# Eight conditioning segments summed by VectorE instead of by TensorE and GpSimd

### Which function is being tuned?

```python
cond = jax.nn.silu(c)                                   # (1, 1024)
for i in range(DEPTH):                                  # 2 layers
    mod = cond @ ada_w[i] + ada_b[i]                    # (1, 6144): six segments of 1024
    sh_m, sc_m, g_m, sh_f, sc_f, g_f = [t[:, None, :] for t in jnp.split(mod, 6, axis=-1)]
    hm = _rms(x, norm_mix[i]) * (1.0 + sc_m) + sh_m
    y = _nsa_mixer(hm, ...) if i == 0 else _mla_mixer(hm, pos, ...)
    x = x + g_m * y
    hf = _rms(x, norm_ffn[i]) * (1.0 + sc_f) + sh_f
    a, b = jnp.split(hf @ ffn_w_in[i], 2, axis=-1)      # hidden width 2816
    x = x + g_f * ((jax.nn.silu(a) * b) @ ffn_w_out[i])
```

### What was edited?

Segments 3 and 4 stay on TensorE. The other eight are summed by VectorE: one scalar_tensor_tensor a chunk (accumulator plus chunk times the conditioning column), put between its low parts. Segment 2 is summed in the first attention and output projection; 5 to 10 in the first feed-forward (three chunks a unit, four in two units, then one after each of 13 half slots of the down part); 11 in the second feed-forward. GpSimd clears accumulators, issues the chunk transfers after VectorE's sums, and rotates the queries. The padding rows come by two transfers from a zero block of the identity. VectorE's feed-forward loop is unrolled, and the idle products before the norms become 21 each. The diff, cut to its core:

```diff
 NSEG = 12
 RING = 4
 DOWN_AHEAD = 3
-IDLE_FIRST, IDLE_SECOND = {2: 29, 7: 23, 10: 21}, 5
+IDLE_FIRST, IDLE_SECOND = (21, 21, 21), 5
 IDLE_KEYS = (2, 6, 2)
 ARING = 3
 HALF = 1024
 AQ = D // 4
 EARLY = 2
-POOL_SEGS = (5, 6, 7, 8, 11)
+PAD = 64
+VEC_SEGS = (2, 5, 6, 7, 8, 9, 10, 11)
 ADA_ORDER = (3, 4, 2, 5, 6, 7, 8, 9, 10, 11)
 BLOCKS = D // AQ
...
             def issue_next(a):
                 if a + ARING < NSEG * KD:
-                    if seg_at(a // KD) not in POOL_SEGS:
+                    if seg_at(a // KD) in VEC_SEGS:
+                        pool.wait_ge(acc_summed, chunks_by_dve(a + 1))
+                    else:
                         pool.wait_ge(ada_used, chunks_by_pe(a + 1))
                     issue(a + ARING)
-            def accumulate(seg):
-                acc = acc_of(seg)
-                if seg == NSEG - 1:
-                    pool.wait_ge(ada_red, ada_at(5))
-                link(nc.gpsimd.memset(acc, 0.0))
-                issue_bias(seg)
-                pool.wait_ge(acc_bias, 16 * (POOL_SEGS.index(seg) + 1))
-                for kt in range(KD):
-                    a = seg * KD + kt
-                    n = a - EARLY * KD
-                    chunk = ada_ring[:, n % ARING, :]
-                    pool.wait_ge(ada_landed[n % ARING], 16 * (n // ARING + 1))
-                    link(nc.gpsimd.tensor_scalar(chunk, chunk, cond_b[:, kt, 0:1], 0.0, ALU.mult, ALU.add))
-                    link(nc.gpsimd.tensor_tensor(acc, acc, chunk, ALU.add))
-                    issue_next(a)
-                pool.sem_inc(acc_pool, 1)
-            def supply(seg):
-                issue_bias(seg)
+            def supply(seg, after_fourth=lambda: None):
                 for kt in range(KD):
                     issue_next(place_of(seg) * KD + kt)
-            for seg in (3, 4, 2):
+                    if kt == 3:
+                        after_fourth()
+            def prepare(seg):
+                n = VEC_SEGS.index(seg)
+                layer, s6 = divmod(seg, 6)
+                link(nc.gpsimd.memset(acc[:, n % 4, :], 0.0))
+                if n > 0:
+                    pool.wait_ge(acc_bias, 16 * n)
+                pool.dma_start(acc[0:1, n % 4, :],
+                               ada_b[layer:layer + 1, s6 * D:(s6 + 1) * D]).then_inc(acc_bias, 16)
+            for seg in (3, 4):
+                issue_bias(seg)
                 supply(seg)
-            pool.wait_ge(slot_used, UP0 + 1)
-            for seg in (5, 6, 7, 8):
-                accumulate(seg)
-            pool.wait_ge(ada_red, ada_at(8))
-            link(nc.gpsimd.memset(q1_t[DQ:P], 0.0))
-            nc.gpsimd.memset(k1_t[DQ:P], 0.0).then_inc(pads_zero, 1)
-            pool.wait_ge(pads_zero, 2)
-            supply(9)
+            pool.wait_ge(slot_used, OUT0)
+            prepare(2)
+            prepare(5)
+            supply(2)
+            pool.wait_ge(o_steps, 8)
+            prepare(6)
+            prepare(7)
+            supply(5)
+            supply(6)
+            def prepare_eighth():
+                pool.wait_ge(ada_red, ada_at(2))
+                prepare(8)
+            def prepare_ninth():
+                pool.wait_ge(ada_red, ada_at(5))
+                prepare(9)
+            supply(7, prepare_eighth)
+            def prepare_tenth():
+                pool.wait_ge(ada_red, ada_at(6))
+                prepare(10)
+            supply(8, prepare_ninth)
+            supply(9, prepare_tenth)
+            supply(10)
+            pool.wait_ge(slot_used, IN1)
+            pool.wait_ge(ada_red, ada_at(10))
+            for dst in (q1_t, k1_t):
+                pool.dma_start(dst[DQ:P].rearrange("p h s -> p (h s)").rearrange("p (n z) -> p n z", z=PAD),
+                               ident[DQ:P, 0:PAD].unsqueeze(1).broadcast_to([P - DQ, H * S // PAD, PAD])).then_inc(
+                                   pads_in, 16)
             pool.wait_ge(k_summed, 1)
             for u in range(3):
                 pool.wait_ge(unit_empty_act, count_before(UNIT_EMPTIED, U_QB1 + u + 1, "act"))
                 v = q_tok[:, :, QU * u:QU * u + QU].rearrange("p t (h d) -> p t h d", h=R)
                 link(rotate(nc.gpsimd, link, scratch[:, 512:1024], v[:, :, :, NOPE:DQ], R, q_factors))
                 pool.sem_inc(q_rotated, 1)
-            supply(10)
-            pool.wait_ge(slot_used, UP1 + 1)
-            accumulate(11)
+            pool.wait_ge(scored, 3 * H)
+            prepare(11)
+            supply(11)
...
+            next_sum = [place_of(VEC_SEGS[0]) * KD]
+            def ada_sum(count=1):
+                for _ in range(count):
+                    a = next_sum[0]
+                    place, kt = divmod(a, KD)
+                    seg = seg_at(place)
+                    m = VEC_SEGS.index(seg)
+                    n = a - EARLY * KD
+                    if kt == 0:
+                        dve.wait_ge(acc_bias, 16 * (m + 1))
+                    else:
+                        dve.wait_ge(acc_summed, KD * m + kt)
+                    dve.wait_ge(ada_landed[n % ARING], 16 * (n // ARING + 1))
+                    total = acc[:, m % 4, :]
+                    nc.vector.scalar_tensor_tensor(total, ada_ring[:, n % ARING, :], cond_b[:, kt, 0:1], total,
+                                                   ALU.mult, ALU.add).then_inc(acc_summed, 1)
+                    next_sum[0] += 1
...
                     if n >= 2 * R + 2 and n % R == 2:
                         finish_step(n // R - 2)
-            def feed_forward(up, down, unit0, tp0, at_start=lambda: None, at_end=lambda: None,
-                             at_last=lambda: None):
+            def feed_forward(up, down, unit0, tp0, sums_in, in_unit=lambda u: None):
                 st0 = counts["st"]
-                def unit(u, i=None):
+                def unit(u):
                     for q in range(4):
                         s = up + 4 * u + 4 + q
-                        if q == 2 and (u > 0 or i is not None):
+                        if q == 2 and u > 0:
                             batch = tp0 + u - 1
-                            dve.wait_ge(st_high, at(i, st0 + u, 2))
-                            cols = bass.ds(at(i, (u - 1) * 512, 1024), 512)
+                            dve.wait_ge(st_high, st0 + u)
+                            cols = slice((u - 1) * 512, u * 512)
                             nc.vector.tensor_tensor(hid_lo[:, cols], tp[batch % 2][:],
                                                     hid_hi[:, cols].bitcast(F32),
                                                     ALU.subtract).then_inc(st_ready, 1)
-                        low(s, i)
+                        low(s)
+                        if q < sums_in(u):
+                            ada_sum()
                     for t in range(T):
-                        dve.wait_ge(silu_ready, at(i, silu0 + T * u + t + 1, 2 * T))
+                        dve.wait_ge(silu_ready, silu0 + T * u + t + 1)
                         ins = nc.vector.tensor_tensor(hid[:, u % 2, t, :], silu_a[:, u % 2, t, :],
                                                       lin[2 * ((unit0 + u) % 2) + t][:, HU:2 * HU], ALU.mult)
                     ins.then_inc(unit_empty_dve, 1)
                 silu0 = counts["silu"]
-                for u in range(3):
+                for u in range(FU):
+                    in_unit(u)
                     unit(u)
-                at_start()
-                with dve.Fori(0, (FU - 5) // 2) as i:
-                    unit(3, i)
-                    unit(4, i)
-                at_end()
-                unit(FU - 2)
-                at_last()
-                unit(FU - 1)
                 counts["silu"] = silu0 + T * FU
                 made[0] = down + 4
                 low_to(down + 5)
...
+                if t == 0:
+                    ada_sum()
...
             def between_items(n):
                 compressed_output(n)
+                if n in (22, 27):
+                    ada_sum()
                 if n % R == 1 and R <= n < 5 * R:
                     low_to(OUT0 + n // R)
                         ALU.subtract).then_inc(st_ready, 1)
             output_low(T_O0)
-            low_to(OUT0 + 8)
+            for last, n in ((5, 2), (6, 2), (7, 1), (8, 0)):
+                low_to(OUT0 + last)
+                ada_sum(n)
             modulation(1, 4)
-            ada_biases(2)
+            low_to(OUT0 + 9)
             ada_row(2, 0)
             dve.wait_ge(ada_out, ada_at(2))
             update_x(U_OUT0, 0, 0, (slot_used, OUT0 + 4))
-            low_to(OUT0 + 10)
             update_x(U_OUT0 + 1, 0, 1, (slot_used, OUT0 + 8), 1)
             normalise_x()
             modulated(UP0)
-            feed_forward(UP0, DOWN0, U_UP0, T_HID0, at_end=lambda: ada_row(5, 1), at_last=lambda: ada_columns(6))
-            low_to(DOWN0 + 19)
-            ada_columns(7)
+            def first_sums(u):
+                if u == FU - 2:
+                    ada_row(5, 1)
+                elif u == FU - 1:
```

(135 more changed lines are left out.)

### What did one profiled run look like?

How to read it: one execution, slowest core, us unless ns; L and a number is a source line. 1 busy time by engine, 2 the same in 40 slices (tenths; PEclk the granted TensorE clock), 3 DMA queues, 4 the chain that set the end, 5 groups by cost and what they waited for, 6 DMA issues and landing times. The chain is left out here.

```text
span 762.0 us, 11217 instructions
## 1 busy us (share of the span) xinstructions
PE 717.5 (94%) x4085; PEld 581.2 (76%) x4085; DVE 518.1 (68%) x940; ACT 374.0 (49%) x696; POOL 273.0 (36%) x261
## 2 busy tenths in 40 slices
PE   4799999889999999999999889989999999999997
PEld 2577768678687888878788777868688888878886
DVE  3357687898466796977656887987567885554544
ACT  2255555576336444444432367776356444444431
POOL 7021211000103998979969641520106960000000
PEclk9999999999999999999999999999999999999999
DMA  8997994030563888896866546801846965654521
GB/s 288 355 371 219 359 353 149 1 112 2 189 197 112 262 286 279 254 298 202 288 242 208 156 161 182 312 12 58 283 158 188 284 215 170 187 185 181 171 106 55
DMA packets 93742, 154.05 MB, mean 202 GB/s; under 512 B 6235, under 2 KB 68320, under 8 KB 93696
## 3 DMA queue, kind: packets, MB, share of 16 engines
q1 hardware_dynamic: 80768, 111.24, 44.1%
q0 software_dynamic: 12928, 42.20, 17.4%
HBM read 151.32 MB, written 1.05 MB: 200 GB/s over the span
## 5 line engine op out<-in xcount | busy, mean ns | idle before, releaser
L1079 DVE TENSOR_TENSOR w_lo<-raw,w_hi 128x1024 fp32r<-128x1024 f32 (+3 forms) x198 | 286.3, 1460 | 146.3 <-ACT w_hi L734 145.8
L734 ACT ACTIVATE w_hi<-raw 128x1024 fp32r<-128x1024 f32 (+3 forms) x198 | 201.4, 1024 | 268.8 <-PE lin L1724 244.6
L1722 PE MATMUL lin<-w_hi,st_hi 128*128 128x512 f32 (+2 forms) x568 | 227.9, 401 | 0.1
L1724 PE MATMUL lin<-w_hi,st_lo 128*128 128x512 f32 (+2 forms) x568 | 219.4, 386 | 0.0
L1723 PE MATMUL lin<-w_lo,st_hi 128*128 128x512 f32 (+2 forms) x568 | 218.8, 385 | 0.0
L602 POOL DMA_DIRECT2D ada_ring<-in_ada_w_dram x80 | 45.2, 566 | 258.5 <-PE sc L1845 221.0
L1722 PEld LDWEIGHTS lin<-w_hi,st_hi 128*128 128x128 f32 x568 | 107.5, 189 | 29.1 <-issue 8.5
L1724 PEld LDWEIGHTS lin<-w_hi,st_lo 128*128 128x128 f32 x568 | 107.4, 189 | 21.3
L1723 PEld LDWEIGHTS lin<-w_lo,st_hi 128*128 128x128 f32 x568 | 107.6, 189 | 19.0 <-issue 0.7
L681 POOL TENSOR_TENSOR pool_acc<-pool_acc,ada_ring 128x1024 f32<-128x1024 f32 x40 | 115.6, 2889 | 3.3
L1722 PE MATMUL lin<-w_hi,hid_hi 128*128 128x512 f32 x176 | 69.7, 396 | 0.4 <-DVE hid L1251 0.4
(11 more groups left out here) (262 smaller groups left out, 889.1 us busy)
## 6 DMA issues: line engine op xcount, KB each, us to landing
raw<-in_ffn_w_in_dram SPq DMA_DIRECT2D x88, 512.0 KB, 5.0
ada_ring<-in_ada_w_dram POOLq DMA_DIRECT2D x80, 512.0 KB, 4.8
raw<-in_ffn_w_out_dram SPq DMA_DIRECT2D x22, 1024.0 KB, 5.3
raw<-in_nsa_w_in_dram SPq DMA_DIRECT2D x10, 1024.0 KB, 12.6
ada_first<-in_ada_w_dram SPq DMA_DIRECT2D x8, 1024.0 KB, 13.1
raw<-in_nsa_cmp_w_dram SPq DMA_DIRECT2D x4, 1024.0 KB, 11.5
raw<-in_nsa_w_out_dram SPq DMA_DIRECT2D x4, 1024.0 KB, 9.5
raw<-in_mla_w_out_dram SPq DMA_DIRECT2D x4, 1024.0 KB, 8.2
```

The source lines that it names most:

```text
L734: nc.scalar.activation(part_of(w_hi, s), raw_part(s), ACT.Copy).then_inc(hi_ready, 1)
L1079: nc.vector.tensor_tensor(part_of(w_lo, s), raw_part(s), part_of(w_hi, s).bitcast(F32), ALU.subtract).then_inc(lo_ready, 1)
L1722: nc.tensor.matmul(bank, a_h, w_h, start=first, stop=False)
L1724: return nc.tensor.matmul(bank, a_l, w_h, start=False, stop=last)
```

### What were the times without the change?

| | before |
|---|---|
| time, median of 3 runs | 763.71 us (763.39 to 764.23) |
| the profiled execution's own time | 763.77 us |
| its span | 762.0 us |
| PE (TensorE matmul) busy | 717.5 us, 94% |
| DVE (VectorE) busy | 518.1 us, 68% |
| ACT (ScalarE) busy | 374.0 us, 49% |
| POOL (GpSimd) busy | 273.0 us, 36% |
| moved by DMA | 154.05 MB, mean 202 GB/s |

### What happened to the run time?

The edit saved 1.5% of the run time.

The changed kernel takes 752.45 us (median of 4 runs, 750.19 to 754.54) against 763.85 us (763.39 to 764.23) before: a ratio of 0.985, 95% interval 0.9822 to 0.9877, faster by 11.4 us. Its runs spread more than those before, and with them the granted clock: 0.989 to 0.997 over the four. The profiled execution shown here took 753.83 us, its span is 752.0 us.

A forecast was written before the change was run, and what follows sets the result against it. TensorE was taken to set the end. Removed chunk products gave 15 x 0.77 = 11.5 us and the second norm 3.5 us, against 2.5 us for column reductions and 1 us for sums: net 11.5 us, so 752 us, range 745 to 760.

The forecast's parts named there:

- Chunk products in the output projections: In the two output projections, ten chunk products lie densely in TensorE's stream; removing them saves 0.77 us each.
- The six products before the ends of the attentions: Six chunk products on TensorE before the ends of the attentions; removing them was counted as worth nothing.
- Eight products in the latent attention: In the latent attention, five of eight removed chunk products count, 0.77 us each; waits for VectorE follow the others.
- GpSimd's silence at the second norm: At the second norm, TensorE's wait and transposes shorten as at the third, where GpSimd is silent: 3.5 us saved.
- Two more column reductions: Sixteen small added products, costing about 2.5 us net of the transposes they replace.
- Sums in the first attention: Sums placed inside the attention were to cost 1 us.
- The feared limit: Transfers too slow: VectorE waits 0.4 us on each of 48 chunks, low parts come late, about 771 us; slower 0.11.

### Why the total was right and three of its steps were not

The measured gain of 11.4 us (763.85 to 752.45 us) has one main cause: GpSimd stopped computing beside VectorE, whose operations at the second norm and at the start of the latent attention it had held up. These two stages became 4.3 and 6.95 us shorter; of the latter, 3.8 to 5.9 us go back to two memsets on GpSimd. With the waits at the ends of the attentions filled by idle products, putting GpSimd work back at the second norm cost 4.1 us, putting its two memsets back in the latent attention 4.2 us. The chunk products taken off TensorE (each 128 x 1024 weights of a conditioning segment) come second: they were worth 7.6 us in the two output projections, of which the clock took about 5 us back in the profiled execution.

The forecast of 752 us had the total because its errors cancelled, and that was luck. By stages of the profiled execution it missed 4.8 us at the output projections and 2.3 us at the first feed-forward on one side; on the other the latent attention gave 3.1 us more than forecast, the two norms 2.3 us more.

- **Chunk products in the output projections, 10 at 0.77 us, 7.7 us: price right, gain lost.** Ten products of that size put back cost 7.6 us. But the two stages shrank by 1.4 and 1.55 us only.
- **The six products before the ends of the attentions "count as nothing": the step that failed.** They filled TensorE's wait for VectorE's last rows. Without them it idled 2.23 and 1.29 us, against 0.80 us and none before; behind the first wait the granted clock was 0.51 over 6.5 us, near the lower level of 1.2 GHz, and over each of the two projections it was 0.88 on average. With idle products in their place both projections ran at full clock and were 4.95 us shorter together. Taken out of the kernel before, with nothing else changed, the same six made it slower, 767.14 against 763.97 us. The Trainium skill, "TensorE: Matmul & The Clock Gate", section "HAM oscillation — how this bites in real kernels", says that a wait can throttle TensorE so that the work behind the wait starts cold. These traces agree: transposes that take 0.65 us took 1.10.
- **Eight products in the latent attention, five counted, 3.85 us: mis-sized.** Put back, the eight cost 1.5 us; the rest of their work stood in waits.
- **What the forecast left out: the padding rows.** The stage of the latent attention fell from 91.62 to 84.67 us. In the kernel before, GpSimd's memsets ran just when VectorE computed the latents' statistics. Timelines of GpSimd and VectorE there, then VectorE's first of these operations in the changed kernel:

```profile
448.05 3.53 POOL L699 MEMSET q_t<- 32x4096 f32 x1 [16.16 <-PE sc L1908]
451.63 3.52 POOL L700 MEMSET k_t<- 32x4096 f32 x1
```
```profile
449.25 2.36 DVE L1092 TENSOR_SCALAR stat<-stat 128x2 f32<-128x2 f32 x2
451.65 3.53 DVE L1097 TENSOR_SCALAR stat<-stat 128x4 int32<-128x4 int32 x1
```
```profile
447.39 0.24 DVE L1111 TENSOR_SCALAR stat<-stat 128x2 f32<-128x2 f32 x2 [0.73 <-ACT proj L1002]
```

  Operations on two and four columns, 0.24 us for the pair and 0.17 us in the changed kernel, took 2.36 and 3.53 us and ended with the memsets (451.61 and 451.58; 455.18 and 455.15); TensorE waited 2.73 us before it could transpose the latents. With zeros brought by transfers both are gone. The memsets alone, put back, lengthened the stage by 5.9 us (wait and fallen clock). Spare work like segment 8's broadcast row, which the change had moved from here into the first feed-forward, lengthened it by 1.65 when put back alone, the eight products by 1.5. The sum exceeds the 6.95 us that the change gave, probably because they overlap; taking the last two off, some 3.8 us are left for the memsets. The Trainium skill, "SBUF — State Buffer", section "Who interferes with whom", says that VectorE and GpSimd share a port pair that one of them locks for a whole instruction while the other fully blocks, that tensor_scalar can take it in a two-port mode, and that an operation with two SBUF inputs collides only with a GpSimd operation that reads. The traces agree: the small operations were held to the memset's end, while, with the memsets put back, four low parts (two inputs) that began before the first memset and ran into it took 3.68 us, as they do without it. Which mode the small operations ran in no row shows.
- **GpSimd's silence at the second norm, 3.5 us: right.** The stage fell by 4.3 us, and rose by 3.95 us when GpSimd was kept busy there, though with another load. In the kernel before, GpSimd's last addition ran beside a low part of VectorE that stands ahead of the norm's statistics; third row, the same low part in the changed kernel:

```profile
428.29 2.70 POOL L681 TENSOR_TENSOR pool_acc<-pool_acc,ada_ring 128x1024 f32<-128x1024 f32 x1
```
```profile
428.68 2.93 DVE L1079 TENSOR_TENSOR w_lo<-raw,w_hi 128x576 fp32r<-128x576 f32 x1
```
```profile
429.92 0.75 DVE L1098 TENSOR_TENSOR w_lo<-raw,w_hi 128x576 fp32r<-128x576 f32 x1
```

- **Two more column reductions, 2.5 us net: too small.** A column reduction costs 1.8 us of a full stream, as the two that the kernel before already had there show, and the transposes that each of them replaces some 0.2 us: 3.2 us net, an estimate from the distances of starts. The first feed-forward grew by 4.8 us, because the broadcast row of segment 8, 1.7 us, moved in with them; that makes 5.3 us, less a wait of TensorE of 0.4 us that is gone. The forecast left this row out at both ends.
- **Sums in the first attention, 1 us: not contradicted.** The stretch grew by 0.9 us, but six profiled kernels with the same sums there, five of them with idle products in the wait at its end, took 193.05 to 195.60 us for it, so a term of 1 us can't be read from it. Not foreseen was 1.5 us at the first norm: before, two low parts (2.35 us) stood between VectorE's updates of x; the change moved them out. This is read from the timelines and was not tested alone.
- **The feared limit, VectorE in order behind chunks that come late: did not happen.** The transfers reached 325 GB/s over 58 us, more than the 314 that the busy share had suggested, and VectorE was busy for 51.9 of those 58 us. In the whole first feed-forward it waited once for a chunk, 1.1 us, and TensorE waited for nothing.

### What carries over to other kernels?

Before counting work inside a wait as free to remove, look what the clock does after that wait: here six products that stood in waits kept two stages at full speed. Without them these stages took 4.95 us longer in the profiled execution, and the median was 2.3 us longer, until idle products replaced them. Where a tiny VectorE operation takes microseconds, look at what GpSimd runs at that moment and whether both end together; even clearing a buffer there can hold up a critical chain, and here a transfer of zeros did not. A total that comes out right proves no term of it: compare stage by stage.

### What did the runs show of the hardware that was not expected?

Two memsets of 32x4096 held VectorE operations of 0.2 us for up to 3.53 us each. TensorE idling for 1.29 us behind an attention was enough, in the profiled execution, to be followed by a stretch at half clock, while idle products of 1.3 us in the same place prevented it. The length of such stretches differed between kernels with the same waits, so that a projection lost 1.4 us in one and 2.6 us in another; why is open.
